# Square root and reciprocal for the inverse norm of q and k

**Profile.** How to read it: one execution, slowest core, us unless ns; L and a number is a source line. 1 busy time by engine, 2 the same in 40 slices (tenths; PEclk the granted TensorE clock), 3 DMA queues, 4 the chain that set the end, 5 groups by cost and what they waited for, 6 DMA issues and landing times. The chain is left out here.

```text
span 2037.9 us, 32738 instructions
## 1 busy us (share of the span) xinstructions
PE 1948.2 (96%) x13844; PEld 1738.6 (85%) x13844; DVE 1281.7 (63%) x1745; ACT 1091.8 (54%) x1464; POOL 103.1 (5%) x70
## 2 busy tenths in 40 slices
PE   6899999999999999999799999999989999998998
PEld 5899989998888888887799988888879999997887
DVE  5888855555435444654787887544558789765453
ACT  5588765545533333434546488625444556883451
POOL 3110100000000000000400000000022000000000
PEclk9999999999999999999899999999999999999999
DMA  5344455444455555564554343313545444342153
GB/s 213 124 176 189 173 195 182 145 145 165 165 187 186 191 188 195 183 240 161 201 189 146 132 158 125 125 64 110 207 171 212 165 147 144 127 145 84 64 195 135
DMA packets 51841, 328.62 MB, mean 161 GB/s; under 512 B 7920, under 2 KB 10096, under 8 KB 13808
## 3 DMA queue, kind: packets, MB, share of 16 engines
q1 hardware_dynamic: 51696, 326.54, 44.4%
HBM read 320.23 MB, written 6.29 MB: 160 GB/s over the span
## 5 line engine op out<-in xcount | busy, mean ns | idle before, releaser
L281 DVE TENSOR_TENSOR w_lo<-w_raw,w_hi 128x2048 fp32r<-128x2048 f32 x288 | 670.8, 2330 | 448.2 <-ACT w_hi L274 447.9
L274 ACT ACTIVATE w_hi<-w_raw 128x2048 fp32r<-128x2048 f32 x288 | 551.8, 1917 | 528.7 <-PE z L308 253.5
L296 PE MATMUL z<-xn_hi,w_hi 128*128 128x256 f32 x2176 | 638.8, 294 | 10.3 <-DVE xn_lo L239 7.4
L296 PE MATMUL z<-xn_hi,w_lo 128*128 128x256 f32 x2176 | 616.3, 283 | 0.0
L296 PE MATMUL z<-xn_lo,w_hi 128*128 128x256 f32 x2176 | 615.6, 283 | 0.0
L296 PEld LDWEIGHTS z<-xn_hi,w_hi 128*128 128x128 f32 x2176 | 413.2, 190 | 27.1 <-issue 16.3
L296 PEld LDWEIGHTS z<-xn_lo,w_hi 128*128 128x128 f32 x2176 | 412.7, 190 | 5.3 <-issue 4.6
L296 PEld LDWEIGHTS z<-xn_hi,w_lo 128*128 128x128 f32 x2176 | 411.3, 189 | 0.0
L308 PE MATMUL z<-w_hi,xn_hi 128*128 128x512 f32 x568 | 226.9, 399 | 0.0
L308 PE MATMUL z<-w_lo,xn_hi 128*128 128x512 f32 x568 | 225.2, 396 | 0.0
L308 PE MATMUL z<-w_hi,xn_lo 128*128 128x512 f32 x568 | 225.1, 396 | 0.0
(11 more groups left out here) (432 smaller groups left out, 2446.8 us busy)
## 6 DMA issues: line engine op xcount, KB each, us to landing
w_raw<-in_w_dram SPq DMA_DIRECT2D x288, 1024.0 KB, 4.8
gate_w<-in_lru_w_dram SPq DMA_DIRECT2D x8, 512.0 KB, 5.7
x_t<-state_dram SPq DMA_DIRECT2D x2, 2048.0 KB, 7.9
x_first<-in_x_dram SPq DMA_DIRECT2D x4, 512.0 KB, 7.1
x_t<-in_x_dram SPq DMA_DIRECT2D x1, 2048.0 KB, 11.8
state_dram<-x_t SPq DMA_DIRECT2D x2, 1024.0 KB, 5.0
pw<-in_pw_dram SPq DMA_DIRECT2D x2, 1024.0 KB, 6.2
state_dram<-x_t SPq DMA_DIRECT2D x8, 256.0 KB, 2.0
```

The source lines that it names most:

```text
L274: act.activation(self.k.w_hi[:, n % SLOTS], self.k.w_raw[:, m % RAW], ACT.Copy).then_inc(self.s.rounded, 1)
L281: dve.tensor_tensor(self.k.w_lo[:, n % SLOTS], self.k.w_raw[:, m % RAW], self.k.w_hi[:, n % SLOTS].bitcast(F32), ALU.subtract).then_inc(se ...
L296: ins = pe.matmul(out, w[:, kk], x[:, kk], start=kk == 0 and j == 0, stop=kk == KT - 1 and j == 2)
```

**Timings so far.**

| What | Value |
|---|---|
| Time, median of 3 runs | 2038.02 us (2037.18 to 2040.96) |
| Profiled execution, its own time | 2039.87 us |
| Its span | 2037.9 us |
| TensorE busy | 1948.2 us, 96% |
| VectorE busy | 1281.7 us, 63% |
| ScalarE busy | 1091.8 us, 54% |
| Stretch 1193 to 1214 us (21 us): TensorE, VectorE, ScalarE busy | 21.00, 19.21, 19.57 us |
| Stretch 1214 to 1235 us (21 us): TensorE, VectorE, ScalarE busy | 20.42, 12.60, 17.25 us |
| VectorE idle before L2124 (12 executions), until ScalarE's `std` | 7.6 us in all |

**Reference program.**

```python
EPS = 1e-6
C_HEADS, C_HEAD_DIM, DEPTH_2 = 6, 128, 2

def l2_norm(x):
    return x * lax.rsqrt(jnp.sum(x * x, axis=-1, keepdims=True) + EPS)

def gated_deltanet(qkv_raw, b_raw, a_raw, conv_w, a_log, dt_bias):
    ...
    qkv = jax.nn.silu(causal_depthwise_conv(qkv_raw, conv_w)).astype(jnp.float32)
    q, k, v = jnp.split(qkv, 3, axis=-1)
    q = l2_norm(q.reshape(bsz, T, C_HEADS, C_HEAD_DIM))
    k = l2_norm(k.reshape(bsz, T, C_HEADS, C_HEAD_DIM))
    ...
    return gated_delta_rule_chunked(q, k, v, g, beta)
```

**Patch.** ScalarE takes a square root of the sums and writes it to `std`. VectorE takes the reciprocal of the 512 columns in place at the head of `norm`, and raises the semaphore that ScalarE's exponential raised. Two other inverse roots of the same form, `root` and `branch_root`, stay as logarithm and exponential.

```diff
                     act.wait_ge(s.summed, h + 1)
                     if h:
                         act.wait_ge(s.norm, 2 * h)
-                    act.activation(std[:], both(z[3]), ACT.Ln, bias=k.eps[:]).then_inc(s.std, 1)
-                    act.wait_ge(s.std, 2 * h + 1)
-                    act.activation(std[:], std[:], ACT.Exp, scale=-0.5).then_inc(s.std, 1)
+                    act.activation(std[:], both(z[3]), ACT.Sqrt, bias=k.eps[:]).then_inc(s.std, 1)
...
                 def norm(h):
+                    dve.wait_ge(s.std, 2 * h + 1)
+                    dve.reciprocal(std[:], std[:]).then_inc(s.std, 1)
                     dve.wait_ge(s.std, 2 * h + 2)
                     dve.scalar_tensor_tensor(out=qk[:, 2 * h], in0=qk[:, 2 * h], scalar=C_DIM ** -0.5, in1=std[:, 0], op0=ALU.mult,
                                              op1=ALU.mult).then_inc(s.norm, 1)
```

**Effect.** Run time went up by 1.2%.

| | Before | After |
|---|---|---|
| Time, median of 4 runs each | 2037.74 us (2037.18 to 2040.96) | 2063.18 us (2062.39 to 2063.40) |
| Ratio after to before | | 1.0121, 95% interval 1.0103 to 1.0138 |
| Span of the profiled execution | 2037.9 us | 2061.6 us |
| TensorE busy | 1948.2 us | 1955.0 us |
| VectorE busy | 1281.7 us | 1323.0 us |

The time lies inside the predicted range of 2045 to 2070 us, 6.2 us above the predicted 2057.

What follows compares the result with a forecast made beforehand. TensorE was taken to bound the kernel, tied to ScalarE and VectorE in the heads' stretch. Terms of 3.5 + 2 + 2 + 1 + 0.5 + 1 made about 10 us a pass, 20 for two: 2057 us, range 2045 to 2070.

Steps and rivals of the forecast that it cites:

- The cost of the reciprocal: On VectorE, a reciprocal of 512 columns estimated from 12 and 32 columns: 3350 ns each, 40 us for 12.
- TensorE's stall at head 2: First pass: the bank's semaphore comes with the reciprocal, at about 1196.3, TensorE wants it at 1193.43: some 2.8 us stall.
- ScalarE's wait for `y_now`: At head 2, ScalarE is pushed by about 3.35 us, up to 1.28 more with the exponential's load; SiLU and squares follow.
- The delay of each head: Heads 2 to 5 of a pass: about 3.5, 2, 2 and 1 us, part of head 3's swallowed by slack.
- The table load: On ScalarE, no fewer loads expected; the softmax's exponential loads its table again, 1.283 us, where VectorE waits for it.
- VectorE's idle 8 us behind head 2: Strongest opposite case: some 8 us idle in 21 takes in the reciprocals, about 2034 us; within 0.2% had chance 0.03.
- The last two norms: End of the heads: root there 1.9 us earlier, reciprocal takes 3.35, net 1.4 us each; summed as 0.5 and 1.
- My 10 us a pass: Sum over the heads' stretch of one pass: about 3.5 + 2 + 2 + 1 + 0.5 + 1 us.

Runs made afterwards that it cites:

- the swap: The changed kernel with open_heads, which writes y_now, put in front of norm at each place and nothing else moved: 2046.91 us, ratio 1.0031.

**Why the direction and the range were right, and the sum was not.**

**The main cause.** The change made the kernel 25.4 us slower (2063.18 against 2037.74 us) because VectorE's reciprocal of 512 columns, 3346 ns, stands in front of `y_now`, the tile that ScalarE waits for before softmax, SiLU and squares, and TensorE in its turn waits for the squares. With `y_now` written before the reciprocal, and nothing else different, the kernel took 2046.91 us, 8.2 us over before. With a multiplication of 2 columns (195 ns) in the reciprocal's place, which leaves the inverse norm out, it took 2039.89 us. (What a kernel costs beyond the one before is counted here from runs of the latter taken together with it, 2038.21 or 2038.67 us.) The second part is the exponential's table load, 1.283 us, which moved behind the late `y_now`: with the load put into ScalarE's wait the kernel took 2052.16 us.

**The cost of the reciprocal: right.** I estimated 3350 ns from reciprocals of 12 and 32 columns, 6.25 ns a column. It measured 3346, and 12 of them added 40.1 us to VectorE.

**TensorE's stall at head 2: right in size, wrong in its role.** I expected 2.8 us of waiting for the bank, and the trace shows 2.80. But with the bank freed already by the square root the kernel took 2066.18 us, no less: TensorE then waited for the squares, and for the softmax's scaling on VectorE. With the swap it waited 7.2 us a pass for the bank and most of the loss was gone all the same. With only the reciprocal added it waited 8.4 us a pass for the bank and 1.4 for the squares; whether an early bank would have helped there wasn't tried.

**ScalarE's wait for `y_now`: right.** In the first pass it rose from 9.2 to 24.3 us, and it did so as well with logarithm and exponential kept and only the reciprocal added (24.2 us; 2056.27 us). So 18.1 us come from the reciprocal without any table effect.

**The delay of each head: right for the reciprocal alone.** Heads 2 to 5 stood in my sum with 3.5, 2, 2 and 1 us, 8.5 in all (the last below my own "1.5 to 3.3 us"). The squares that follow each of the four reciprocals show how much later each step came, against the kernel before, in one execution of each kernel:

| Kernel | First pass, us | Second pass, us |
|---|---|---|
| The change | 4.8, 2.6, 3.1, 3.4: 13.9 | 4.8, 3.2, 3.3, 4.8: 16.1 |
| Only the reciprocal added, logarithm and exponential kept | 3.4, 1.1, 1.7, 2.0: 8.2 | 3.4, 1.8, 1.9, 3.3: 10.4 |
| The change, with the table loaded during ScalarE's wait | 3.4, 2.0, 1.7, 2.0: 9.0 | 3.4, 1.8, 1.9, 3.3: 10.4 |

With no table load behind `y_now` the heads cost 8.2 to 10.4 us against my 8.5, and part of each later 3.35 us was swallowed, as I had said.

**The table load: the term that was missing.** I said that the exponential would load its table again, up to 1.283 us, on the softmax's path. In the head-by-head sum it got no term of its own. It is what sets the first row of the table apart from the others, 5.7 us in either pass against the second row and 4.9 and 5.7 against the third. Loading the table while ScalarE waits took the kernel from 2063.18 to 2052.16 us. I also said that there would be no fewer loads; 12 went and 10 came. The load's price depends on where it lands. With the reciprocal away the rest of the change costs about 2 us (2039.89 us, not told apart from before). So 18.1 (reciprocal alone) and 1.7 (the rest alone) don't add up to 25.4. That the load falls into slack which a late `y_now` has used up fits this, but isn't tested apart.

The Trainium skill, ScalarE: Activation LUTs, section Table sets, says that an exponential followed by a square root needs two loads since their sets differ. The trace agrees, with 10 loads in front of the softmax's exponential against 2 before. The same section of the Trainium skill says that a logarithm followed by an exponential needs one load. Here the trace of the kernel before differs, with 12 loads at the logarithm (L1717) and 12 at the exponential (L1719), and the measurement decides. The Trainium skill's section What ACT_TABLE_LOAD costs, on the same page, gives 1283 ns for a load and about 1380 ns for a drain with it. The load took 1283 ns here; from the end of one activation to the start of the next a switch took 1.31 us, so the trace differs on the drain, and the measurement decides.

**VectorE's idle 8 us behind head 2.** I had named them as what could take in the reciprocals. They were a wait for ScalarE (`conv`, L1691), which was late by the same chain; in the kernel after VectorE still stands 7.03 us there, and such waits come to 17.5 us in the first pass, against 17.3 before. With `y_now` written first the same waits shrank to 8.8 us: only then did the idle time take in the reciprocals.

**The last two norms: I counted 0.5 and 1 us, and time came back.** VectorE no longer waited for `std` (7.6 us before, 0.6 after). From the fourth step to L2329 the first pass fell from 13.9 us to 9.5 (11.6 at L2329 less the 2.1 that were there in front of the heads), the second from 16.1 to 13.8 (23.5 less 9.7). The kernel with only the reciprocal added gave back 2.2 and 0.1 us there, the one with the table loaded early 4.2 and 2.3. They differ in the exponential and its load, which the square root spares ScalarE, so that saving seems worth about 2 us a pass at the last two norms. Why the first pass gives back some 2 us more than the second in every one of them isn't shown. My 10 us a pass stand against 9.5 and 13.8: the missing load and the time that came back cancel in the first pass. For two passes the sum gives 2038 + 20 = 2058, 1 us over the 2057 that I wrote.

**The second pass** lost 4.3 us more than the first. The granted clock may bear on this. The two passes in the kernel before (us of the stretch, busy us of each engine, then granted clock, DMA share, GB/s):

```profile
1172.00:1325.00 153.00, 142.10 (x1106) 131.78 (x1105) 108.37 (x200) 121.18 (x210) 4.82 (x6) 0.97 0.37 135
1700.00:1860.00 160.00, 150.67 (x1228) 140.04 (x1227) 117.62 (x214) 123.28 (x217) 4.83 (x6) 0.99 0.37 132
```

and after:

```profile
1172.00:1325.00 153.00, 137.36 (x1026) 126.90 (x1024) 122.32 (x194) 111.71 (x193) 4.82 (x6) 0.97 0.37 131
1700.00:1860.00 160.00, 144.56 (x1091) 134.07 (x1090) 129.45 (x211) 110.96 (x196) 4.57 (x6) 0.97 0.35 126
```

In the first pass the share is the same. In the second it falls from 0.99 to 0.97, which over 160 us is some 3.2 us of full clock if TensorE sets the pace all the time, an estimate with 1.6 us of rounding either way. I had no term for it, and it isn't tested apart.

**What stays open.** With `y_now` on time 8.2 us remain, and with norm moved further behind and the bank freed early 6.4. The rival that VectorE simply has 40 us more to do can hold at most this part. With `y_now` on time TensorE still waits 7.2 us for the reciprocal's semaphore in the first pass, and ScalarE's wait for weights from DMA is 15.2 us there, against 11.9 after the change. Yet at L2329 of the first pass that kernel is 0.3 us ahead of the one before (1396.97 against 1397.30), at a granted clock of 1.00 against 0.97 from 1172 to 1325 us, and at L2329 of the second pass 7.1 us behind (1932.23 against 1925.08), at 0.97 against 0.99 from 1700 to 1860 us. So a part of the 8 us may be the clock; what they consist of wasn't tried further.

**What to carry to other kernels.**

Before work is moved to an engine with idle time, look at what stands behind it in that engine's order and who waits for it. 40 us of reciprocals, with the table load that moved beside them, cost 25.4 us in front of the tile that ScalarE waited for and 8.2 us just behind it. Don't count idle time as room if it ends with the engine that is being delayed. Give every cost that you name a term in the sum. And when a function is replaced on ScalarE, list which later function found its table in place: the load moves there, and it should be put where the engine waits anyway.

**What the runs showed of the hardware that I had not expected.**

- VectorE's reciprocal in f32 takes 3346 ns for 512 columns, while the multiplications of 256 columns beside it take 425 and 419 ns. Per column that is 6.5 ns against 1.6 to 1.7.
- The switch to another table costs only the load itself in the timeline: `y_hi` ends at 1199.96, the load starts at 1199.98, and the exponential starts at 1201.27.
- TensorE's granted clock fell behind some stalls. In the second pass of the kernel after, TensorE stood 3.70 us for the squares until 1774.96 us, and the stretches around it (granted clock third from the end) were:

```profile
1772.00:1776.00 4.00, 1.04 (x2) 0.56 (x3) 0.45 (x1) 3.97 (x8) 0.00 (x0) 0.77 0.00 0
1776.00:1780.00 4.00, 4.00 (x17) 3.48 (x16) 3.89 (x6) 3.97 (x7) 0.00 (x0) 0.50 0.02 6
```

  A share of 0.50 is the lower of the two levels, 1.2 of 2.4 GHz, with TensorE busy all of the 4 us: part of what this stall cost came after it. It was not so behind every stall. The 2.80 us for `std` in the first pass, which ended at 1198.53, were followed by 1.00 in the stretch from 1200 to 1204 us.
